# Second block: three query and key tiles row by row, head means two tiles later, squares split for two rounded products

## The diff under test

`project_two` becomes `project_first` (the same code; its other callers pass two items as before) and takes three query tiles row by row here. The head means of tiles 0 and 1 come after the projection of tile 3, those of tile i - 2 after tile i, those of 13 and 14 after tile 15, and that of 15 after the first of the four parts of the values. ScalarE rounds the squares into SQH, VectorE subtracts for SQL, and the head mean is two products of rounded operands with MEAN_R, a rounded copy of `headmean`, in place of one in fp32. The copies of the projections go through three buffers, the new ones lie where V1 will be written. New semaphores: mean_r, square_hi, square_lo.

```diff
--- before.py
+++ after.py
@@ -148,6 +148,11 @@
+def qk_sums(i):
+
+    return [0, 1] if i == 3 else [13, 14] if i == 15 else [i - 2] if i > 3 else []
...
@@ -211,12 +216,13 @@
     for i in range(16):
         g(("qk1", i))
-        if i:
-            g(("qksum", i - 1))
-    g(("qksum", 15))
+        for j in qk_sums(i):
+            g(("qksum", j))
     for v in range(4):
         for t in range(6):
             g(("v1", v, t))
+        if v == 0:
+            g(("qksum", 15))
...
@@ -394,7 +400,18 @@
             OL2 = sb("OL2", [P, KT_D, NX], F32R, s)
             sb("beside_ol", [P, KT_D * (N1 - NX)], F32, s)
+            with ExitStack() as s2:
+                SQ = []
+                for x in range(4):
+                    sb(f"first_v_of_{x}", [P, 256], F32, s2)
+                    SQ.append(sb(f"SQ{x}", [P, N1], F32R, s2))
+                SQH, SQL = SQ[0::2], SQ[1::2]
+                sb("first_v_of_4", [P, 256], F32, s2)
+                RAW2 = sb("RAW2", [P, N1], F32, s2)
+                sb("first_v_of_5", [P, 256], F32, s2)
+                MEAN_R = sb("MEAN_R", [P, P], F32R, s2)
             V1 = sb("V1", [P, 6, D], F32, s)
+            QK_RAW = (S0, S1, RAW2)
...
@@ -1050,16 +1070,22 @@
                 full(g)
                 if i == 0:
                     act.wait_ge(h_ready, 3 * KT_D)
+                if i >= 3:
+                    act.wait_ge(qk_done, i - 2)
+                nc.scalar.activation(QK_RAW[i % 3][:, 0:n], pair(g)[:, 0:n], ACT.Copy).then_inc(raw_copied, 1)
+                if i:
+                    act.wait_ge(square_lo, i)
+                nc.scalar.activation(S2[:, 0:n], pair(g)[:, 0:n], ACT.Square).then_inc(ps_free[g % 4], 1)
+                free(g)
                 if i >= 2:
-                    act.wait_ge(qk_done, i - 1)
-                nc.scalar.activation((S0, S1)[i % 2][:, 0:n], pair(g)[:, 0:n], ACT.Copy).then_inc(raw_copied, 1)
-                if i:
-                    full(GROUP["qksum", i - 1])
-                nc.scalar.activation(S2[:, 0:n], pair(g)[:, 0:n], ACT.Square).then_inc(ps_free[g % 4], 1)
-                if i:
-                    qk_root(i - 1)
-            full(GROUP["qksum", 15])
-            qk_root(15)
+                    full(GROUP["qksum", i - 2])
+                nc.scalar.activation(SQH[i % 2][:, 0:n], S2[:, 0:n], ACT.Copy).then_inc(square_hi, 1)
+                if i == 0:
+                    nc.scalar.activation(MEAN_R[:], c_("headmean"), ACT.Copy).then_inc(mean_r, 1)
+                if i >= 2:
+                    qk_root(i - 2)
+            full(GROUP["qksum", 14])
+            qk_root(14)
             for w in range(4):
                 ahead(TILE["v1", 2 * w])
                 for t in range(6):
@@ -1068,6 +1094,10 @@
                     nc.scalar.activation(V1[:, t, 256 * w:256 * w + 256], pair(g)[:, 0:256], ACT.Copy)\
                       .then_inc(ps_free[g % 4], 1)
                 ahead(TILE["v1", 2 * w + 1])
+                if w == 0:
+                    full(GROUP["qksum", 15])
+                    qk_root(15)
+
...
@@ -1679,12 +1709,23 @@
                 dve.wait_ge(qk_rstd, i + 1)
                 dve.wait_ge(raw_copied, i + 1)
                 dst = (QT1 if i < 8 else KT1)[:, i % 8, 0:n]
-                nc.vector.scalar_tensor_tensor(dst, (S0, S1)[i % 2][:, 0:n], qg8[:] if i < 8 else v("kg"), S3[:, 0:n],
+                nc.vector.scalar_tensor_tensor(dst, QK_RAW[i % 3][:, 0:n], qg8[:] if i < 8 else v("kg"), S3[:, 0:n],
                                                ALU.mult, ALU.mult).then_inc(qk_done, 1)
+
+            def square_lower(i):
+
+                n = NX if i < 8 else N1
+                dve.wait_ge(square_hi, i + 1)
+                nc.vector.tensor_tensor(SQL[i % 2][:, 0:n], S2[:, 0:n], SQH[i % 2][:, 0:n].bitcast(F32), ALU.subtract)\
+                  .then_inc(square_lo, 1)
             dve.wait_ge(qg_done, 1)
             for i in range(16):
-                qk_norm(i)
+                square_lower(i)
+                if i >= 2:
+                    qk_norm(i - 2)
+            qk_norm(14)
+            qk_norm(15)
...
@@ -2267,20 +2308,26 @@
             norm(2)
             def qk_sum(i):
-                g = GROUP["qk1", i]
-                pe.wait_ge(ps_free[g % 4], turn(g) + 1)
-                plain(GROUP["qksum", i], c_("headmean"), S2, NX if i < 8 else N1)
+                g = GROUP["qksum", i]
+                empty(g)
+                pe.wait_ge(mean_r, 1)
+                for x, (sq, written) in enumerate(((SQH, square_hi), (SQL, square_lo))):
+                    pe.wait_ge(written, i + 1)
+                    for cols in column_parts(NX if i < 8 else N1):
+                        ins = nc.tensor.matmul(pair(g)[:, cols], MEAN_R[:], sq[i % 2][:, cols], start=(x == 0), stop=(x == 1))
+                ins.then_inc(ps_full[g % 4], 1)
             for i in range(16):
                 if i == 0:
-                    project_two([(GROUP["qk1", j], TILE["q1", j], NX) for j in range(2)], (HH2, HL2), 2)
-                elif i > 1:
+                    project_first([(GROUP["qk1", j], TILE["q1", j], NX) for j in range(3)], (HH2, HL2), 2)
+                elif i > 2:
                     project(GROUP["qk1", i], TILE["q1" if i < 8 else "k1", i % 8], (HH2, HL2), NX if i < 8 else N1)
-                if i:
-                    qk_sum(i - 1)
-            qk_sum(15)
+                for j in qk_sums(i):
+                    qk_sum(j)
             for w in range(4):
                 values("v1", (HH2, HL2), w, N1)
+                if w == 0:
+                    qk_sum(15)
```

More of the change, by code:

```diff
@@ L563, in build @@
         raw_copied = sem("raw_copied")
+        mean_r = sem("mean_r")
+        square_hi = sem("square_hi")
+        square_lo = sem("square_lo")
         qk_rstd = sem("qk_rstd")
@@ L2045, in project, with project_first @@
                 ins.then_inc(ps_full[g % 4], 1)
-            def project_two(items, h, r, between=lambda k, part: None):
+            def project_first(items, h, r, between=lambda k, part: None):
                 for g, tile, n in items:
@@ L2180, in _ @@
                 if i == 0:
-                    project_two([(GROUP["in1", j], TILE["in1", j], N1) for j in range(2)], H1, 0, second_half)
+                    project_first([(GROUP["in1", j], TILE["in1", j], N1) for j in range(2)], H1, 0, second_half)
                 elif i > 1:
@@ L2245, in mlp_up @@
                         if i == 0:
-                            project_two([(GROUP["up", layer, 0, j], TILE["up", layer, 0, j], MLP_N[layer]) for j in range(2)],
+                            project_first([(GROUP["up", layer, 0, j], TILE["up", layer, 0, j], MLP_N[layer]) for j in range(2)],
                                         MLP_H[layer], r)
@@ L2379, in _ @@
                 if i == 0:
-                    project_two([(GROUP["in3", j], TILE["in3", j], N2) for j in range(2)], H4, 4)
+                    project_first([(GROUP["in3", j], TILE["in3", j], N2) for j in range(2)], H4, 4)
                 elif i > 1:
@@ L2495, in _ @@
             H5 = (HH5, HL5)
-            project_two([(GROUP["q4", 0], TILE["q4", 0], NX), (GROUP["k4", 0], TILE["k4", 0], N2)], H5, 5)
+            project_first([(GROUP["q4", 0], TILE["q4", 0], NX), (GROUP["k4", 0], TILE["k4", 0], N2)], H5, 5)
             for w in range(4):
```

## The program it belongs to

```python
def _rms(x, g):
    xf = x.astype(jnp.float32)
    y = xf * lax.rsqrt(jnp.mean(xf * xf, axis=-1, keepdims=True) + EPS)
    return y.astype(x.dtype) * g

def _heads(h, w, g=None):
    b, n, _ = h.shape
    t = (h @ w).reshape(b, n, -1, HEAD_DIM)
    return t if g is None else _rms(t, g)
...
        q = _heads(hx, w[:, :hd], na_q_g[j])
        k = _heads(hx, w[:, hd:2 * hd], na_k_g[j])
        v = _heads(hx, w[:, 2 * hd:])
        k_c = _heads(hc, w[:, hd:2 * hd], na_k_g[j])
        v_c = _heads(hc, w[:, 2 * hd:])
        x = x + gx1 * (_neighbourhood_attention(q, k, v, k_c, v_c, na_rpb[j]) @ na_w_out[j])
```

## Baseline

| | us |
|---|---|
| median of 3 runs (2297.25 to 2299.9) | 2297.68 |
| the profiled execution, its own time | 2299.31 |
| its span in the profile | 2297.5 |
| TensorE busy in the span | 2144.0 (93%) |
| VectorE busy | 1220.5 (53%) |
| ScalarE busy | 785.5 (34%) |
| GpSimd busy | 674.9 (29%) |

### One profiled run, no edit

How to read it: one execution, slowest core, us unless ns; L and a number is a source line. 1 busy time by engine, 2 the same in 40 slices (tenths; PEclk the granted TensorE clock), 3 DMA queues, 4 the chain that set the end, 5 groups by cost and what they waited for, 6 DMA issues and landing times.

```text
span 2297.5 us, 33033 instructions
## 1 busy us (share of the span) xinstructions
PE 2144.0 (93%) x13426; PEld 1835.8 (80%) x13426; DVE 1220.5 (53%) x1594; ACT 785.5 (34%) x1267; POOL 674.9 (29%) x314
## 2 busy tenths in 40 slices
PE   4998989999999998998999999999999896999987
PEld 3888878888888885888777888887997795977766
DVE  3885767544455646551954222224898314166652
ACT  2312232221222224333864332232333633355542
POOL 0322323222222222222983444443031124200002
PEclk9999999999999999999999999999998797999998
DMA  7443415233242311222322333333221011211110
GB/s 291 129 147 129 138 38 175 92 100 110 82 155 100 119 56 54 60 64 63 32 57 83 99 92 100 91 92 92 74 83 56 1 56 55 65 56 56 56 47 37
DMA packets 74953, 199.92 MB, mean 87 GB/s; under 512 B 25296, under 2 KB 26576, under 8 KB 74832
## 3 DMA queue, kind: packets, MB, share of 16 engines
q1 hardware_dynamic: 73648, 197.60, 27.9%
q10 hardware_dynamic: 1184, 0.61, 0.1%
HBM read 194.51 MB, written 2.10 MB: 86 GB/s over the span
## 4 chain that ended last, share of the span: by engine, by line
PE 83%; DVE 7%; POOL 3%; issue 3%; ACT 2%; DMA 1%; SPq 0%; DVEq 0%; ACTq 0%
PE ps L2044 59%; PE ps L2159 5%; PE ps L2516 5%; PE ps L2059 3%; POOL NAP L856 2%; PE ps L2069 1%; DVE ada_acc L1386 1%; PE ps L2083 1%; PE ps L2220 1%; PE ps L2540 1%; DVE S L1454 1%; DVE UC L1751 1%; PE ps L2076 1%; PE ps L2552 1%; POOL S L826 1%
## 5 line engine op out<-in xcount | busy, mean ns | idle before, releaser
L809 POOL TENSOR_TENSOR WL<-raw,WH 128x1024 fp32r<-128x1024 f32 x215 | 523.3, 2437 | 1327.4 <-ACT WH L906 1327.2
L906 ACT ACTIVATE WH<-raw 128x1024 fp32r<-128x1024 f32 x260 | 273.2, 1054 | 487.7 <-PE ps L2044 459.1
L2044 PE MATMUL ps<-HH,WH 128*128 128x512 f32 (+2 forms) x1568 | 424.5, 337 | 2.5 <-DVE HL L1853 2.5
L2044 PE MATMUL ps<-HH,WL 128*128 128x512 f32 (+2 forms) x1568 | 416.8, 332 | 0.0
L2044 PE MATMUL ps<-HL,WH 128*128 128x512 f32 (+2 forms) x1568 | 416.7, 332 | 0.0
L2044 PEld LDWEIGHTS ps<-HH,WH 128*128 128x128 f32 x1568 | 251.2, 188 | 36.9 <-issue 3.2
L2044 PEld LDWEIGHTS ps<-HL,WH 128*128 128x128 f32 x1568 | 250.7, 188 | 32.8 <-issue 1.4
L2044 PEld LDWEIGHTS ps<-HH,WL 128*128 128x128 f32 x1568 | 250.7, 188 | 32.6
L2044 PE MATMUL ps<-GH,WH 128*128 128x512 f32 (+1 forms) x896 | 267.5, 356 | 3.0 <-issue 3.0
L2044 PE MATMUL ps<-GH,WL 128*128 128x512 f32 (+1 forms) x896 | 264.8, 353 | 0.0
L2044 PE MATMUL ps<-GL,WH 128*128 128x512 f32 (+1 forms) x896 | 264.6, 353 | 0.0
(11 more groups left out here) (269 smaller groups left out, 3388.0 us busy)
## 6 DMA issues: line engine op xcount, KB each, us to landing
raw<-stream SPq DMA_DIRECT2D x260, 512.0 KB, 3.6
ring<-stream SPq DMA_DIRECT2D x80, 512.0 KB, 3.7
ADA<-stream SPq DMA_DIRECT2D x4, 2048.0 KB, 20.9
XT<-rpb SPq DMA_DIRECT2D x128, 24.0 KB, 2.4
XT<-xT SPq DMA_DIRECT2D x1, 2048.0 KB, 8.6
out<-XT SPq DMA_DIRECT2D x8, 256.0 KB, 2.0
V1s<-V SPq DMA_DIRECT2D x6, 256.0 KB, 4.6
XT<-ctxT SPq DMA_DIRECT2D x1, 1024.0 KB, 11.2
```

The costliest lines, as they stand in the source:

```text
L809: nc.gpsimd.tensor_tensor(WL[:, slot, :], raw[:, slot, :], WH[:, slot, :].bitcast(F32), ALU.subtract).then_inc(lo_done[slot], 1)
L906: nc.scalar.activation(WH[:, slot, :], raw[:, slot, :], ACT.Copy).then_inc(hi_done[slot], 1)
L2044: ins = nc.tensor.matmul(pair(g)[:, cols], lhs, x[:, k, cols], start=first, stop=last)
```

## On the chip

The edit hardly moved the run time (-0.35%).

The median of 9 runs is 2291.87 us (2288.94 to 2294.01) against 2299.9 us for the kernel before, now also of 9 runs (2296.68 to 2301.12). The ratio is 0.9965, with a 95% interval of 0.9955 to 0.9974: faster by 8.0 us, where 12.5 were forecast, and 0.9 us above the forecast range.

The account below looks back on a forecast made before the run. TensorE's own work was taken to bound the projections, and VectorE's HL the norm's last rows before them. Savings of 7.8, 0.9 and 5.6 us, in all 14.3, less 1 to 2.5 given back, led to 2285.2 us, between 2281.5 and 2291.

Parts of the forecast that it names:

- Head means as two rounded products: In the projections: eight query sums save 0.39 us each and eight key sums 0.59, 7.8 us in all.
- A third tile row by row: In the norm's last rows: three added products, 0.7 us a row, fit TensorE's idle time; gain 5.6 us.
- the three terms of the forecast: Cheaper head means 7.8 us, last sum moved amid the values 0.9, third tile in the norm's rows 5.6; in all 14.3.
- Copy, square, rounding, root, reciprocal and product form a loop: ScalarE and VectorE in the projections: about 6.5 us a query tile against TensorE's 6.1, key tiles 9.2 against 9.1.
- It gives back 1 to 2.5 us: In the query projections: PSUM pairs come free a few tenths late for some tiles, costing 1 to 2.5 us.
- The VectorE subtraction, slowed by GpSimd: Strongest rival, in every tile's loop: over 1 us more per tile, 16 us in all, time 2299 us; no chance of its own.
- The attention behind only moves forward: Behind the stage: the attention only starts earlier; no size given.

## Review

### Why the prediction missed: the loop was seen, its end was not

The kernel became faster by 8.0 us (ratio 0.9965, 0.9955 to 0.9974), where 12.5 were forecast with 2281.5 to 2291 us as the range and 2291.87 came out. The main cause is a ring of waits between ScalarE and VectorE, which took over the pace from TensorE: with one more buffer for the raw copies (ScalarE's copies of the projections out of PSUM), and nothing else changed, the kernel is 13.1 us faster than the one before (ratio 0.9943, 0.9930 to 0.9955), close to what was forecast for the change itself.

- *Head means as two rounded products save 0.39 us a query tile and 0.59 a key tile.* Right: the sum of 512 columns fell from 0.86 to 0.47 us and that of 768 from 1.29 to 0.69 (read with the fourth raw buffer, where they stand in the chain of waits).
- *A third tile row by row takes its 5.60 us off the path, and tile 3's WL, the lower half of its weights, comes just in time.* Nearly right. TensorE waited 1.1 us for that WL, and the norm's rows, with more matmuls beside them, took 28.28 us where they took 27.69. With the fourth raw buffer, where little else holds TensorE, the projections took 106.2 us against 120.9, 14.0 less when the last head mean, since moved, is left out; the three terms of the forecast came to 14.3.
- *Copy, square, rounding, root, reciprocal and product form a loop of about 6.5 us a query tile and 9.2 a key tile.* Right in kind, and close in size: 6.62 and 9.40, against 6.07 and 9.09 on TensorE. That it came so close was in part luck: the root, which was in the sum, runs beside the subtraction, which was left out and has its place, and the two take nearly the same (0.67 and 0.69 us for a query tile).
- *It gives back 1 to 2.5 us among the query tiles; key tiles run 9.2 us against 9.1 and have PSUM pairs to spare.* Here the forecast failed: it took off 1.8 us for the loop, and the fourth raw buffer, which takes the copies out of it, gave back 5.1 by the ratios. Among the projections the loop did cost 2.2 us (108.4 against 106.2 with the fourth raw buffer). But each key tile fell behind by 0.3 us and not 0.1, and the lag that the spare PSUM pairs took up was not gone, only put off. TensorE reached the values at 1001.4 us and used three more pairs; the fourth was held by tile 14's head mean until ScalarE's root, last link of the loop, freed it at 1012.7. That cost 2.9 us beyond the usual step from one matmul's start to the next, and 1.8 us behind it, where TensorE's granted clock had a mean of 0.83 over 10 us after 1.00 before: products 0.21 us apart, where 0.117 is usual, show it at the lower of its two levels, 1.2 GHz, for a part of them, and then at 2.4 GHz again. The loop was compared with TensorE tile by tile, and not followed to the stage that needs its last result.
- *The VectorE subtraction, slowed by GpSimd, might add over 1 us to every tile's loop.* This rival did not come true: the subtraction takes 0.78 us in the mean for a query tile and 0.96 for a key tile.
- *The attention behind only moves forward.* Not contradicted: from the end of the values to the end of the program the changed kernel's profile has 1215.4 us and that of before 1219.4. That difference, and 3.2 us the other way ahead of the stage, lie in code that both kernels share, and their cause is open.

In all the stage gained 6.4 us of the 14.3 summed up: 2.4 short in the projections, 4.9 lost in the values beside the moved head mean, 0.6 in the norm's rows. That the loop is the cause, and not the load of VectorE, was shown by giving VectorE more of the same work: with the subtraction done twice the changed kernel took 2303.5 us, 12 us longer, and with the fourth raw buffer beside it 2287.1, no longer than without. That the split of the squares makes the loop longer than TensorE's tile was seen with the head means in fp32 again, all else as changed: the first reciprocals came 5.93 us apart where TensorE takes 6.45 a tile, and there was no wait at the values. But that kernel took 2297.0 us where 2293 were expected, and its remaining loss is explained only in part.

One further step of the forecast was its base: it counted from 2297.68 us, the median of 3 runs, while 9 runs of the same kernel have 2299.9. Of the 6.7 us between the forecast 2285.2 and the measured time, 2.2 are the base and 4.5 the gain.

In the Trainium skill, the page "Perfetto Trace Analysis", section "Optimization Strategy", says that gaps which repeat on the engine that should be saturated can mean that there are too few buffers for the next tile. The cause was just that here, but TensorE hardly showed it: it sat idle for 2.4 us in the 108 us of projections, and the repeated gap, 3.3 us a query tile and 5.3 a key tile, was ScalarE's, ahead of its copy.

### What to carry to other kernels

When several engines hand tiles round, write the ring out: from one release of a buffer to the next release of the same kind, all operations in line, and compare its length with the pace of the engine that sets the time. If the ring is longer, here by 0.3 to 0.6 us a tile, spare buffers only put the lag off; follow it to the next stage that needs the last buffer, and sum it there. A new operation with a long lag wants its buffers counted for that lag: one more raw copy was worth 5 us here, beside the change's own 8.

### What the runs showed of the hardware that was not expected

One wait of TensorE, 2.7 us in the list of waits and 2.9 beyond the usual step from matmul to matmul, was followed by 10 us at a granted clock of 0.83, which cost 1.8 us more, 4.7 in all. With 0.6 us of waiting at the same place, in the kernel with the fourth raw buffer, and with 1.5 us, in the one that has the subtraction twice beside it, the values ran at 1.00 throughout.

The operations that write the norm's rows were slower beside a third tile. The groups by form, 861 to 895 us, first of the kernel before and then of the kernel after:

```profile
L959 ACT ACTIVATE HH<-S,mod 128x512 fp32r<-128x512 f32 x8 | 9.7, 1216 | 0.0
L1494 DVE SCALAR_TENSOR_TENSOR HL<-S,mod,HH 128x512 fp32r<-128x512 f32 x8 | 9.4, 1173 | 0.0
```

```profile
L979 ACT ACTIVATE HH<-S,mod 128x512 fp32r<-128x512 f32 x8 | 10.3, 1284 | 0.0
L1524 DVE SCALAR_TENSOR_TENSOR HL<-S,mod,HH 128x512 fp32r<-128x512 f32 x8 | 10.0, 1245 | 0.0
```

Each takes some 0.07 us longer, with TensorE reading HH and HL for three tiles instead of two; why was not tried.
